# Weight slots joined in pairs: one transfer of 1 MB with 8 KB per partition for groups on own tokens, in place of two of 512 KB with 4 KB

## The diff under test

A pair of neighbouring chunks of one group shares one slot of twice the size. The weights lie in HBM in blocks of four contraction tiles (8 KB for each partition). Own groups load the whole pair by one transfer, issued at the pair's first chunk, and both chunks wait for that one load. Wide groups still load by halves of 512 KB, each 4 KB for each partition out of a row of 8 KB, with a semaphore for each half. A slot is released when the pair's second chunk has been multiplied. The slot sets are halved in number, and the two sets of one slot ("queries", "gated") go: at most 15 double slots after the "scan" set is gone, in place of 32 single ones. What TensorE, ScalarE and VectorE compute is the same.

```diff
-SLOT_SETS = {"first": (0, 12), "scan": (SCAN_C[1] + 23, 2), "keys": (QK_C[3] + 15, 4), "queries": (QK_C[3] + 16, 1),
-             "values": (PV_C[1] + 18, 2), "gated": (PV_C[1] + 19, 1), "split": (LAST["v1"] + 24, 2), "tokens": (KMT_C + 20, 2),
-             "mixed": (LAST["o3"] + 20, 2), "window": (LAST["xv"] + 22, 6)}
+SLOT_SETS = {"first": (0, 6), "scan": (SCAN_C[1] + 23, 1), "keys": (QK_C[3] + 15, 2),
+             "values": (PV_C[1] + 18, 1), "split": (LAST["v1"] + 24, 1), "tokens": (KMT_C + 20, 1),
+             "mixed": (LAST["o3"] + 20, 1), "window": (LAST["xv"] + 22, 3)}
 ONCE = ("scan",)
-SLOT, BEFORE, USE, _free = [], [], [], []
+def pair_of(c):
+    return ORDER[c][0], ORDER[c][1] // 2
+
+SLOT, BEFORE, LOADED, _free, _held, _loads = {}, {}, [], [], {}, {}
 for _c in range(END):
     for _n, (_at, _k) in SLOT_SETS.items():
         if _c == _at:
             _free = [((_n, i), None) for i in range(_k)] + _free
-    _s, _before = _free.pop(0)
-    SLOT.append(_s)
-    BEFORE.append(_before)
-    USE.append(0 if _before is None else USE[_before] + 1)
-    if _s[0] not in ONCE:
-        _free.append((_s, _c))
+    _b = pair_of(_c)
+    if _b not in SLOT:
+        SLOT[_b], BEFORE[_c] = _free.pop(0)
+        _held[_b] = 2
+    _held[_b] -= 1
+    if not _held[_b] and SLOT[_b][0] not in ONCE:
+        _free.append((SLOT[_b], _c))
+
+    _half = ORDER[_c][1] % 2 if _b[0] in WIDE else 0
+    if _b[0] in WIDE or _c in BEFORE:
+        _loads[(*SLOT[_b], _half)] = _loads.get((*SLOT[_b], _half), 0) + 1
+    LOADED.append(((*SLOT[_b], _half), 16 * _loads[(*SLOT[_b], _half)]))
...
                 t = tiles[KT * i]
-                n = col0 // NB * (ROWS[weight] // (KT * P)) + t // KT
-                sp.dma_start(raw_of(c).rearrange("p k n -> p (k n)"), A[weight][n])\
-                  .then_inc(loaded[SLOT[c]], 16)
+                n = col0 // NB * (ROWS[weight] // (2 * KT * P)) + t // (2 * KT)
+                name, k = SLOT[pair_of(c)]
+                if g in WIDE:
+                    h = i % 2 * KT * NB
+                    sp.dma_start(raw_of(c).rearrange("p k n -> p (k n)"), A[weight][n][:, h:h + KT * NB])\
+                      .then_inc(loaded[LOADED[c][0]], 16)
+                elif new:
+                    sp.dma_start(raw[name][:, k].rearrange("p k n -> p (k n)"), A[weight][n]).then_inc(loaded[LOADED[c][0]], 16)
...
             def own(g, i, c):
                 tiles = GROUPS[g][2]
-                pe.wait_ge(loaded[SLOT[c]], 16 * (USE[c] + 1))
+                pe.wait_ge(loaded[LOADED[c][0]], LOADED[c][1])
```

More of the change, by code:

```diff
@@ L189 @@
             _free = [((_n, i), None) for i in range(_k)] + _free
-    _s, _before = _free.pop(0)
-    SLOT.append(_s)
-    BEFORE.append(_before)
-    USE.append(0 if _before is None else USE[_before] + 1)
-    if _s[0] not in ONCE:
-        _free.append((_s, _c))
-AFTER_ONCE = 1 + max(c for c, s in enumerate(SLOT) if s[0] in ONCE)
+    _b = pair_of(_c)
[9 more added lines that the diff above has]
+    LOADED.append(((*SLOT[_b], _half), 16 * _loads[(*SLOT[_b], _half)]))
+AFTER_ONCE = 1 + max(c for c in range(END) if SLOT[pair_of(c)][0] in ONCE)
 STAGED = {"q0": ("q", 0), "q1": ("q", 1), "yr0": ("y", 0), "yr1": ("y", 1)}
@@ L273, in slots @@
         def slots(name, on):
-            shape = [P, SLOT_SETS[name][1], KT, NB]
+            shape = [P, SLOT_SETS[name][1], 2 * KT, NB]
             with ExitStack() as loads:
@@ L284, in build @@
             h_own, yT = sb("h_own", [P, RT, T], on=early), sb("yT", [P, RT, T], on=early)
-        slots("gated", ctx)
+        sb("gated_end", [P, 2 * NB])
         with ExitStack() as early:
             qT = sb("qT", [P, H, 2 * T], on=early)
-        slots("queries", ctx)
+        sb("queries_end", [P, 2 * NB])
         q_sq = sb("q_sq", [P, 4, 2 * T])
@@ L359, in build @@
         aux = [ctx.enter_context(nc.psum_tensor(f"aux{i}", [P, NB], F32)) for i in range(2)]
-        loaded = {s: sem(f"loaded{s[0]}_{s[1]}") for s in sorted(set(SLOT))}
+        loaded = {s: sem(f"loaded{s[0]}_{s[1]}_{s[2]}") for s in sorted({at for at, _ in LOADED})}
         hi_ready, lo_ready, w_used = sem("hi_ready"), sem("lo_ready"), sem("w_used")
@@ L414, in raw_of @@
         def raw_of(c):
-            return raw[SLOT[c][0]][:, SLOT[c][1]]
+            n, k = SLOT[pair_of(c)]
+            h = ORDER[c][1] % 2
+            return raw[n][:, k, KT * h:KT * (h + 1)]
         def lo_of(c):
-            return w_lo[SLOT[c][0]][:, SLOT[c][1]]
+            n, k = SLOT[pair_of(c)]
+            h = ORDER[c][1] % 2
+            return w_lo[n][:, k, KT * h:KT * (h + 1)]
         def pair(src, j):
@@ L438, in _ @@
                 weight, col0, tiles = GROUPS[g]
-                if BEFORE[c] is not None:
+                new = c in BEFORE
+                if new and BEFORE[c] is not None:
                     sp.wait_ge(w_used, BEFORE[c] + 1)
-                elif SLOT[c] == ("scan", 0):
+                elif new and SLOT[pair_of(c)] == ("scan", 0):
                     sp.wait_ge(h_ready, 2)
-                elif SLOT[c] == ("keys", 0):
+                elif new and SLOT[pair_of(c)] == ("keys", 0):
                     b, r = AUX[("qk", 3)]
                     sp.wait_ge(aux_free[b], r + 1)
-                elif SLOT[c] == ("values", 0):
+                elif new and SLOT[pair_of(c)] == ("values", 0):
                     b, r = AUX[("pv", 1)]
                     sp.wait_ge(aux_done[b], r + 1)
-                elif SLOT[c] == ("gated", 0):
-                    sp.wait_ge(r_ready, 1)
-                elif SLOT[c] == ("split", 0):
+                elif new and SLOT[pair_of(c)] == ("split", 0):
                     sp.wait_ge(mem_hi, KD)
@@ L460, in _ @@
                     sp.wait_ge(mem_sq, KC)
-                elif SLOT[c] == ("tokens", 0):
+                elif new and SLOT[pair_of(c)] == ("tokens", 0):
                     b, r = AUX[("kmt", 1)]
                     sp.wait_ge(aux_done[b], r + 1)
-                elif SLOT[c] == ("mixed", 0):
+                elif new and SLOT[pair_of(c)] == ("mixed", 0):
                     sp.wait_ge(w_used, LAST["o3"] + 1)
-                elif SLOT[c] == ("window", 0):
+                elif new and SLOT[pair_of(c)] == ("window", 0):
                     sp.wait_ge(w_used, LAST["xv"] + 1)
                 t = tiles[KT * i]
-                n = col0 // NB * (ROWS[weight] // (KT * P)) + t // KT
-                sp.dma_start(raw_of(c).rearrange("p k n -> p (k n)"), A[weight][n])\
-                  .then_inc(loaded[SLOT[c]], 16)
+                n = col0 // NB * (ROWS[weight] // (2 * KT * P)) + t // (2 * KT)
[6 more added lines that the diff above has]
+                    sp.dma_start(raw[name][:, k].rearrange("p k n -> p (k n)"), A[weight][n]).then_inc(loaded[LOADED[c][0]], 16)
                 if c < KC:
@@ L1130, in _ @@
                     n = WIDE_AT[c]
-                    act.wait_ge(loaded[SLOT[c]], 16 * (USE[c] + 1))
+                    act.wait_ge(loaded[LOADED[c][0]], LOADED[c][1])
                     if n >= RING:
@@ L1487, in blocks @@
         k, n = a.shape
-        return np.ascontiguousarray(a.reshape(k // (KT * P), KT, P, n // NB, NB).transpose(3, 0, 2, 1, 4).reshape(-1, P, KT * NB))
+        return np.ascontiguousarray(a.reshape(k // (2 * KT * P), 2 * KT, P, n // NB, NB).transpose(3, 0, 2, 1, 4).reshape(-1, P, 2 * KT * NB))
     a = {n: np.asarray(x) for n, x in inputs.items()}
```

## The computation

```python
D_MODEL, SEQ, MEM_LEN, D_FF = 2048, 256, 256, 5632      # float32 throughout

h = rmsnorm(x, attn_norm)
q, k, v, xr, yr = split(h @ w_in)                        # w_in 2048 x 5120
o_attn = differential attention over q, k, v (8 heads, chunk-causal, T5 bias), subln
o_rnn = rmsnorm(RG_LRU(causal_conv(xr)) * gelu(yr))
x = x + concat(o_attn, o_rnn) @ w_out                    # 2048 x 2048
x = x + cross_attention(rmsnorm(x), rmsnorm(mem))        # xq_w, xk_w, xv_w 2048 x 512, xo_w 512 x 2048
g, u = split(rmsnorm(x) @ w_gate_up)                     # 2048 x 11264
x = x + (silu(g) * u) @ w_down                           # 5632 x 2048
```

## The kernel as it stood

| | before |
|---|---|
| time, median of 3 runs | 664.65 us |
| the profiled execution's own time | 664.11 us |
| its span | 662.3 us |
| TensorE matmul busy | 565.7 us (85%) |
| DMA, mean over the span | 300 GB/s |
| bytes moved | 198.74 MB |
| loads of q1 (the weight queue), share of 16 engines' span | 89.6% |
| TensorE busy and DMA share, 130 to 200 us | 70.00 of 70 us; 0.84 |
| TensorE busy and DMA share, 400 to 500 us | 75.12 of 100 us; 1.00 |
| chain that ended last: DMA, PE | 48%, 43% |

### Its profile

One profiled execution on the slowest core, in us unless ns is written; L12 is line 12 of the kernel. 1 busy time (PEld: TensorE's weight loads), 2 busy tenths in 40 slices (PEclk: granted clock), 3 DMA queues, 4 the chain that ended last, 5 costly groups with the idle time before them and its releaser, 6 DMA issues.

```text
span 662.3 us, 6524 instructions; the slowest of 8 cores (655.5 to 662.3 us)
## 1 busy us (share of the span) xinstructions
PE 565.7 (85%) x2494; PEld 276.4 (42%) x2494; DVE 169.3 (26%) x259; ACT 186.2 (28%) x308; POOL 73.7 (11%) x83
## 2 busy tenths in 40 slices
PE   4899999999999999989999878776776887777775
PEld 3665665666678744537433231221221321212111
DVE  3965256634859413241110000000000000000000
ACT  5824377538669323232211000010000001000000
POOL 4903020121105300030020000000000000000000
PEclk9999999999999999989999989999999699999999
DMA  8997988777899499999999999999999999999994
GB/s 247 315 314 224 300 274 253 243 234 231 267 302 310 134 326 326 335 305 341 334 314 336 330 319 348 325 322 335 317 336 322 315 342 325 321 340 328 313 346 154
DMA packets 56423, 198.74 MB, mean 300 GB/s; under 512 B 6296, under 2 KB 7192, under 8 KB 56392
## 3 DMA queue, kind: packets, MB, share of 16 engines
q1 hardware_dynamic: 53856, 193.22, 89.6%
q10 hardware_dynamic: 1816, 2.83, 2.1%
q0 software_dynamic: 720, 2.27, 1.2%
HBM read 197.38 MB, written 0.92 MB: 299 GB/s over the span
## 4 chain that ended last, share of the span: by engine, by line
DMA 48%; PE 43%; issue 3%; SPq 2%; POOL 2%; ACT 1%; DVE 1%; ACTq 0%; POOLq 0%
PE acc L660 15%; DMA raw_first<-in_w_gate_up 11%; DMA raw_split<-in_w_gate_up 9%; PE acc L649 8%; PE acc L651 7%; PE acc L650 7%; DMA raw_window<-in_w_gate_up 6%; DMA raw_keys<-in_w_gate_up 6%; DMA raw_first<-in_w_down 6%; DMA raw_first<-in_w_in 5%; DMA raw_window<-in_w_down 3%; DMA raw_keys<-in_w_down 3%; PE aux L673 2%; SPq L473 1%; PE acc L673 1%
## 5 line engine op out<-in xcount | busy, mean ns | idle before, releaser
L649 PE MATMUL acc<-w_hi,xT 128*128 128x512 f32 x256 | 107.4, 419 | 12.3 <-ACT w_hi L1137 9.5
L651 PE MATMUL acc<-w_hi,xT 128*128 128x512 f32 x256 | 101.6, 397 | 0.0
L660 PE MATMUL acc<-raw_first,x2T 128*64 128x512 f32 x276 | 73.6, 631 | 23.1 <-DMA raw_first<-in_w_gate_up 22.6
L1467 DVE TENSOR_TENSOR w_lo_first<-raw_first,w_hi 128x1024 fp32r<-128x1024 f32 x53 | 67.7, 1279 | 75.4 <-ACT w_hi L1142 75.4
L650 PE MATMUL acc<-w_lo_first,xT 128*128 128x512 f32 x216 | 85.8, 397 | 0.0
L1438 DVE TENSOR_TENSOR hT<-gate,acc 128x256 f32<-128x256 f32 x11 | 4.6, 422 | 254.3 <-ACT gate L1113 254.3
L649 PEld LDWEIGHTS acc<-w_hi,xT 128*128 128x128 f32 x256 | 48.7, 190 | 50.2 <-issue 32.7
L1142 ACT ACTIVATE w_hi<-raw_first 128x1024 fp32r<-128x1024 f32 x53 | 55.3, 1052 | 25.2 <-DMA raw_first<-in_w_in 12.1
L1108 ACT ACTIVATE accs<-acc,rs 128x512 f32<-128x512 f32 x22 | 15.1, 687 | 143.7 <-PE acc L660 138.2
L651 PEld LDWEIGHTS acc<-w_hi,xT 128*128 128x128 f32 x256 | 48.5, 189 | 11.5
L660 PEld LDWEIGHTS acc<-raw_first,x2T 128*64 128x64 f32 x276 | 15.7, 138 | 70.7 <-DMA raw_first<-in_w_gate_up 51.8
(11 more groups left out here) (251 smaller groups left out, 571.4 us busy)
## 6 DMA issues: line engine op xcount, KB each, us to landing
raw_first<-in_w_in SPq DMA_DIRECT2D x78, 512.0 KB, 7.3
raw_first<-in_w_gate_up SPq DMA_DIRECT2D x67, 512.0 KB, 19.3
raw_window<-in_w_gate_up SPq DMA_DIRECT2D x33, 512.0 KB, 19.2
raw_keys<-in_w_gate_up SPq DMA_DIRECT2D x21, 512.0 KB, 19.5
raw_first<-in_w_out SPq DMA_DIRECT2D x20, 512.0 KB, 11.8
raw_first<-in_w_down SPq DMA_DIRECT2D x15, 512.0 KB, 19.3
raw_values<-in_w_gate_up SPq DMA_DIRECT2D x12, 512.0 KB, 19.3
raw_split<-in_w_gate_up SPq DMA_DIRECT2D x12, 512.0 KB, 19.9
```

Of the source, the lines that this page charges most:

```text
L649: pe.matmul(to, x_h, hi[:, k, :], start=first, stop=False)
L651: mm = pe.matmul(to, x_l, hi[:, k, :], start=False, stop=last)
L660: mm = pe.matmul(bank(g)[k * T:(k + 1) * T, :], stationary(g, tiles[n]), raw_of(c)[:, k, :], start=i == 0, stop=n >= len(tiles) - KT)
L1467: dve.tensor_tensor(lo_of(c), raw_of(c), w_hi[:, n % RING].bitcast(F32), ALU.subtract).then_inc(lo_ready, KT)
```

## A guess before measuring

Loads were taken to bound the kernel from about 290 us, TensorE before 230 us. From 664.65 us, 15 us were saved, 3.2 and 1.1 us added, giving about 654 us, range 640 to 669.

## Timing with the edit

The edit cost 0.87% of the run time.

The change makes the kernel slightly slower: 668.99 us (median of 7 runs) against 664.53 us, ratio 1.0087 with an interval of 1.0049 to 1.0124, which is 5.8 us. In the profiled executions the spans of the eight cores lie further apart after the change, 653.8 to 667.2 us against 655.5 to 662.3 us: their mean rises by 1.6 us, from 658.7 to 660.2 us, and the slowest core by 4.9 us.

What follows compares the result with a forecast made beforehand.

Steps and rivals of the forecast that it cites:

- the loads set the time from about 290 us on: From about 290 us to the end loads limit, DMA share 1.00 at 329 GB/s; before 230 us TensorE sets the pace.
- The gain in rate: From 290 us to the end, half the transfers and longer runs raise the rate 4%, saving 15 us.
- The two slots lost: When loads become the limit, two of 32 slots gone means 1 MB less loaded ahead, costing 3.2 us.
- The last transfer: At the end, four tiles arrive at once and half their products move behind the last arrival, costing 1.1 us.
- the term for the release of slots in pairs: Where wide and own groups take turns, paired release stalls some loads, but TensorE sets the pace; nothing put in.
- The way to a slower kernel that was named: Before 230 us, coarser slots lower DMA share by 0.04, 7 us; time 676 us; slower by over 2%: chance 0.11.
- Its other condition: In the slower case, HBM itself holds the rate at 329 GB/s, so that nothing is saved.

Runs made afterwards that it cites:

- wide blocks whole: The change with each 512 KB half of a wide block laid as one whole piece in HBM, against the change; ratio 0.9978 to the kernel before.
- late pairs and the rest whole: Kernel before with 1 MB pair loads in 8 KB rows only for gate, up and down, single slots and whole 512 KB blocks earlier; 650.13 us, ratio 0.9862.

## Review

### Why the prediction was wrong

The forecast was 654 us, 10.6 us less than before, and the change took 5.8 us more. Its 668.99 us lie at the very end of the stated range, 669 us, with the direction missed.

The main cause of the measured slowdown is that fewer bytes have been loaded when the loads take over: by 290 us a core had moved 76.2 MB after the change against 79.7 before (means of eight cores), which is 10 us of loading, and the faster rate behind it returns 8 us; the slowest core loses more than the mean. Two parts of the change take these bytes, and they cost about the same.

- The double slots. With the late rate unchanged and no halved read in the kernel, double slots and joined loads of 4 KB runs cost 1.4%, 9.5 us. With wide blocks whole and gate, up and down loaded alike by pairs of 1 MB, double slots and joined loads ahead of gate cost 1.2%, 7.6 us (ratio 0.9978 against 0.9862 with single ones there). Double slots without the joined load, with every block read by halves, cost 5.5 us, with 3.5 us of uncertainty; how much of the price is the joined load's was not settled.
- The read of half rows. The change lays all weights in rows of 8 KB for each partition, but the wide groups (those needed for all tokens) still load 512 KB at a time, 4 KB out of each row. With that alone undone, the change went from 0.9% slower to 0.2% faster (ratio 1.0087 to 0.9978, 7.2 us). Put into the kernel before with nothing else, and so for the own groups too, that layout made it 2.3% slower (15.4 us, interval 12 to 19).

Against both stands the longer run of 8 KB, worth 10.9 us (ratio 1.0144 with 1 MB transfers in 4 KB runs, 0.9978 with 8 KB runs, all blocks whole in both). 7.2 + 9.5 - 10.9 is 5.8 us, the measured loss; as each figure is the step from one kernel to the next, the three add up by construction, and in another order of steps each would differ, as the 7.6 us beside the 9.5 show.

Point by point:

- That the loads set the time from about 290 us on, and that TensorE does before, was right. On core 5 the DMA share is 1.00 from 400 to 500 us in both kernels.
- The gain in rate was put at 4%, 15 us, between bounds of nothing and 8%. The mean of the cores went from 330 to 337 GB/s, about 2%, and 8 us over the last 372 us; with both losses out, the rate is 341 to 343 against the 333 to 334 of 4 KB runs measured beside it, 2.4 to 2.9%. The mechanism was half wrong: the sum took the halved number of transfers and of small packets and the longer runs together. Transfers of 1 MB made of 4 KB runs, with half the small packets, moved 333 GB/s, as those of 512 KB did. The run is what counts. The Trainium skill, page "DMA: Bandwidth & Descriptors", section "Bandwidth", advises batches of 1 MiB or more. Here a load of 512 KB late in the kernel lands 19.3 us after its issue and takes 1.59 us at 329 GB/s, so that about 12 are queued (an estimate from these two), and the step from 512 KB to 1 MB gave nothing by itself.
- The two slots lost were put at 3.2 us. Taking them alone out of the kernel before cost 0.23%, 1.5 us. The last transfer was put at 1.1 us; the last products took 1.94 us and not 1.08, which is 0.9 us.
- The step that failed is the term for the release of slots in pairs: "TensorE sets the pace there and the share of 0.84 leaves room; I put nothing in". The double slots, with the joined loads that they hold, cost 7.6 to 9.5 us, most of it ahead of 290 us: with them and no halved read 76.7 MB were moved by then against 79.7, which is 9 us at 333 GB/s. A stretch in which TensorE has no gap is also the one that fills the slots for the next. With loads issued in order, one late release holds up every load behind it: between 230 and 245 us the DMA share on core 5 fell from 1.01 to 0.58, with TensorE busy for 15.00 of 15 us in both.
- Not seen at all was that the change touches the loads of the wide groups too. Their size and number stay, and only the pitch in HBM changes, but between 60 and 200 us the engines moved 277 to 283 GB/s of busy time with all loads halved, against 316 to 325 with none halved on single slots. The missing rate shows in two places: fewer bytes ahead by 290 us (75.8 MB with all loads halved against 79.7), and a later round trip of the bias table through HBM. In the four kernels with halved reads the read back was issued at 70 to 74 us, in the five without at 63 to 64 us (means of eight cores). On the slowest core of the change it was issued at 76.9 us; VectorE then waited 16.7 us for the table and TensorE 10.7 us behind VectorE.
- A stretch without gaps also carries a lag along. TensorE reached the same product of the attention at 224.2 us after the change against 220.8 before (means of eight cores), and at 233.0 against 218.5 on the slowest core, and its releases of slots came later by as much. With wide blocks whole it was there at 222.4 us, with late pairs and the rest whole at 221.0.
- The way to a slower kernel that was named, a lower DMA share ahead of 230 us pushing loads behind, is right in kind and wrong in place. Ahead of 230 us the share fell by 0.02 in the mean of the cores, from 0.84 to 0.82, and not by 0.04 (which would be 9 us of 230, where 7 was written); between 230 and 290 us it fell from 1.00 to 0.90, which is 6 us. Its other condition, a rate held at 329 GB/s, was not met, as the rate rose, and so the time is 669 and not 676 us.

What stays open is why half rows are slow ahead of 290 us and not behind 400 us. In the projections a wide and an own group take turns, so that two first halves are followed by two second halves, and fewer loads are queued (in the kernel before, one lands 7.3 us after its issue there and 19.3 us late in the kernel); behind 290 us first and second halves take turns and many are queued. No run tells these apart. The Trainium skill, page "DMA: Bandwidth & Descriptors", section "Latency and other measured facts", reports slower copies between HBM tensors for row pitches of large powers of two, 207 GB/s at 512 KiB falling to 103 at 4 MiB, and infers that the partitions' streams fall on the same channels of HBM. Whether the slower rate at a pitch of 8 KB here has anything to do with that, no run here shows.

### What to carry to other kernels

When a layout is changed for one kind of load, list every other load that reads the same tensor, and lay each block so that each transfer reads one whole piece; a row that is read by halves can cost more than the longer row gains. Try coarser buffers first where the loads already set the time: kept to gate, up and down, with the rest as before, the same joined load made the kernel 1.4% faster. And a stretch with a full TensorE is not free ground: read the DMA share there, and count the bytes moved by the time at which the loads take over.

### What the runs showed of the hardware that was not expected

- In the last stage, at a DMA share of 1.00, runs of 8 KB moved more than runs of 4 KB: 336 to 338 GB/s against 329 to 331 in the first measurement, 341 to 343 against 333 to 334 in the later ones (means of eight cores). Transfers of 1 MB made of 4 KB runs moved 333, the same as transfers of 512 KB.
- 512 KB read as 4 KB of every 8 KB moved 277 to 283 GB/s of busy time between 60 and 200 us, whole blocks on the same single slots 316 to 325; in the saturated stretch behind 400 us both moved 329 to 334.
- The bias table goes to HBM by one transfer of 640 KB on another queue. With halved weight loads beside it, its read back could be issued only 6 to 10 us later.
